# Attention weights turned by a product with a diagonal matrix of reciprocals, in place of a scaling pass and a transpose

## The chip, the cores and the metric

One core of one Trainium2 chip runs the whole program. The metric is device time in microseconds for one execution of the kernel, as the median of several runs. Lower is better.

## What is computed

Two layers of a streaming encoder for two request groups, a prompt of 512 tokens and a sample of 32 tokens, in float32. Layer 0 is a pair of gated recurrences, layer 1 a pair of attentions; each is followed by a SwiGLU block. The change lies in the attentions of layer 1. Cut to what matters:

```
def fox_attention(q, k_all, v_all, logf_all, q_start):        # 8 heads
    logits = einsum('bqhd,bshd->bhqs', qb, k_all) * hd ** -0.5
    logits = logits + cum_q - cum_k
    logits = where(key_pos <= q_pos, logits, -inf)
    p = softmax(logits, axis=-1)
    return einsum('bhqs,bshd->bqhd', p, v_all)

def dsa_attention(...):                                        # 8 query heads, 2 key heads
    # only the top keys by an indexer's score stay, the others are masked
    p = softmax(where(valid, logits, -inf), axis=-1)
    o = einsum('bqgnk,bqkgd->bqgnd', p, v_sel)
```

For each row of queries the kernel takes the maximum, the exponentials with their sum, and the reciprocal of the sum. The weights are then needed with the keys on the partitions, so that TensorE can multiply them with the values.

## The kernel before, in words

TensorE (PE) does the large products of the two layers and of the SwiGLU blocks. Each float32 weight chunk of 512 KB is loaded by SyncE's queue, split by ScalarE (ACT) into a high part (`hi`, L699) and by GpSimd (POOL) into a low part (`lo`, L617), and multiplied in three products (L1179 in most of the program). This part is laid out in a fixed order and surrounds the attention stage.

The attention stage is a hand-written pipeline over 52 groups, `groups[x]`, two for each of 26 steps `s` (NS is 13, NX is 26). A group is one head and some of its 128-query tiles. For each of the 16 heads there are three groups: tiles 0 and 1 together (128 and 256 keys), tile 2 (384 keys), tile 3 (512 keys). Four further groups hold the sample's queries, four heads at once, with 288 keys (128, 128 and 32). In blocks of 128 keys a head has 1 + 2 + 3 + 4 = 10 pieces, so that all groups together have 16 x 10 + 4 x 3 = 172 pieces.

For a group `x` the work goes round the engines:

- PE: `masks(x)` (bf16 products, L1666 to L1677) and `logits(s)` (L1692 to L1701) into a PSUM bank `lbank(x)`, one of a ring of six.
- VectorE (DVE): `maxima(x)`, L2329.
- ACT: `exps(x)`, L1002: the exponentials go to `prob[x % 4]` in SBUF, their sums to `psums`. From the fifth group on it waits until group x - 4 has been turned.
- DVE: `sums(x)`, L2336: the reciprocals `rec` of the sums, which is signalled by `at_r`.
- POOL: `attention()`, L591: it scales `prob[x % 4]` by `rec` in place, signalled by `at_p`. After some odd groups (`lo_after`) POOL also makes the low part of a weight chunk, L617.
- PE: `turn(x)`, L1713: after `at_p` it transposes the scaled weights, a piece at a time, from SBUF into `lbank(x)`, signalled by `at_t`.
- ACT (even groups, L1017 and L1021) and DVE (odd groups, L2349 and L2353): `copy_turned(s)` copies the turned weights into `pt`.
- PE: `values(s - 1)`, one step later, multiplies `pt` with the values (L1745, and L1737 for the sample).

On PE a step `s` runs in this order: half of a weight chunk's product (`half_job`, L1362, or from step 13 on `first_rows`, L1377), `turn(2s)`, `turn(2s + 1)`, `masks` of the groups of step s + 2, `values(s - 1)`, and `logits(s + 2)`. `last_rows` (L1391) takes that place near the end. PE thus has a product of another kind ahead of each pair of turns, and what it turns was scaled while it did that product.

Outside attention there are transposes of the same form (L1505, L1789, L1795) and plain float32 products with full 128 by 128 weights (L1491, L1549, L1737), which serve as measures below. In the rows, `prob` has the name `arena` for three of its four buffers and `m_only` for the fourth; `rec` is part of `small`.

The change touches the sub-function `attention()` of the POOL program and `turn(x)` of the PE program:

```
for x in range(2 * NX):                       # POOL
    pool.wait_ge(at_r, x + 1)
    ... prob[x % 4] is scaled by rec, one instruction for each tile
    ins.then_inc(at_p, 1)
def turn(x):                                  # PE
    pe.wait_ge(at_p, x + 1)
    ... pe.transpose(lbank(x), prob[x % 4] piece, ident)
    mm.then_inc(at_t, 1)
```

Of the kernel before, what the change touches and what calls it, by code (L numbers as in the profile page):

```python
# [30 lines left out]
ALU = mybir.AluOpType  # L31
ACT = mybir.ActivationFunctionType
F32 = mybir.dt.float32
# [5 lines left out]
P = 128  # L39
# [20 lines left out]
def build(nc, I, O):  # L60
# [3 lines left out]
    T = TP + TS  # L64
    KT = D // P
    NT = TP // P
# [14 lines left out]
    KS = PAST + TS  # L81
# [147 lines left out]
    with ExitStack() as ctx:  # L229
        def sb(name, shape, dt=F32):  # L230
            return ctx.enter_context(nc.sbuf_tensor(name, shape, dt))
# [3 lines left out]
        def sem(name):  # L235
            if name not in sems:
                sems[name] = ctx.enter_context(nc.semaphore(name))
            return sems[name]
# [4 lines left out]
        o_at = nc.sbuf_base  # L243
# [3 lines left out]
        idx2 = nc.alloc_sbuf_tensor_at("idx2", [P, TP], F32, offset=o_at + 4 * 4 * T)  # L247
        xs_m1 = nc.alloc_sbuf_tensor_at("xs_m1", [P, KT, TS], F32, offset=o_at + 4 * (2 * KT - 1) * T)
        parts_m1 = nc.alloc_sbuf_tensor_at("parts_m1", [P, 512], F32, offset=o_at + 4 * (2 * KT - 2) * T)
        fold = sb("fold", [P, TS])  # L250
        ident = sb("ident", [P, P])
        identb = sb("identb", [P, P], BF16)
# [157 lines left out]
        def last(u):  # L410
# [46 lines left out]
        prob = [x_area[:, 512 * r:512 * (r + 1)] for r in range(3)] + [m0_only[:, 0:512]]  # L457
# [4 lines left out]
        nmx, psums, rec = (small[:, 9 + 8 * n:17 + 8 * n].rearrange("p (r j) -> p r j", j=2) for n in range(3))  # L462
# [6 lines left out]
        at_m, at_l, at_mx, at_e, at_r, at_p, at_t, at_v, at_h, at_o = (sem(n) for n in (  # L469
            "att_masks", "att_logits", "att_max", "att_exp", "att_rec", "att_probs", "att_turned", "att_values",  # L470
            "att_hi", "att_lo"))
# [11 lines left out]
        groups, pairs_end = [], []  # L483
# [23 lines left out]
        def lbank(x):  # L507
            return ps[:, ring[x % 6], :]
# [71 lines left out]
        def _(pool):  # L580
            ch = Chain(pool, pool_s)

            def attention():

                lo_after = {min(2 * s + 5, 2 * NX - 1): [c] for s, c in hi_at.items()}
                lo_after[3] = [C_DQ[0], C_DK]
                for x in range(2 * NX):
                    pool.wait_ge(at_r, x + 1)
                    for j, (i, c, nk) in enumerate(groups[x][1] or [(NT, 0, KS)]):
                        p_ = prob[x % 4][:, c:c + nk]  # L590
                        ins = pool.tensor_scalar(p_, p_, rec[:, x % 4, j:j + 1], None, ALU.mult)  # L591
                    ins.then_inc(at_p, 1)
                    for c in lo_after.get(x, []):
                        lo(c)
# [18 lines left out]
            def lo(c, it=0):  # L613

                pool.wait_ge(hi_done, c + 1 + 4 * it)
                s = c % SLOTS
                pool.tensor_tensor(wl[:, s, :], raw[:, s, :], wh[:, s, :].bitcast(F32), ALU.subtract).then_inc(lo_done, 1)  # L617
# [45 lines left out]
            for b in range(3):  # L663

                ins = pool.affine_select(out=sel[0:96], in_=sel[0:96], compare_op=ALU.not_equal, fill=1.0, base=-32 * b,
                                         pattern=[[-1, CH], [0, P]], channel_multiplier=1)
# [5 lines left out]
            for c in range(C_M1, C_DQ[0]):  # L672
                lo(c)

                if c - LEAD in C_CK + C_CQ[0:2]:
                    k = c - LEAD
                    tile = kT[:, C_CK.index(k), :] if k in C_CK else qT[:, C_CQ.index(k), :]
                    wait_freed(pool, k)
                    pool.tensor_tensor(tile, tile, rstd[:, :], ALU.mult).then_inc(k_scaled, 1)
            attention()  # L680
            los(C_F[1], C_END)

# [475 lines left out]
        def _(pe):  # L1158
# [48 lines left out]
            for k in range(KT):  # L1207
                mm = pe.transpose(ps[:, 3, k * TS:(k + 1) * TS], xs_in[:, k * P:(k + 1) * P], ident[0:TS, 0:TS])
# [427 lines left out]
            def attention():  # L1636
# [69 lines left out]
                def turn(x):  # L1706

                    pe.wait_ge(at_p, x + 1)
                    tiles = groups[x][1]
                    n = KS if tiles is None else tiles[-1][1] + tiles[-1][2]  # L1710
                    for c in range(0, n, P):
                        m = min(P, n - c)
                        mm = pe.transpose(lbank(x)[0:m, c:c + P], prob[x % 4][:, c:c + m], ident[:, :])  # L1713
                    mm.then_inc(at_t, 1)

                def values(s):
# [40 lines left out]
                for s in range(2 * NS + 1):  # L1757
                    if s + 1 < NF:
                        half_job(s + 1)
                    for n in pieces(s, False):  # L1760
                        first_rows(n)
                    if s == 2 * NS - 1:
                        pe.wait_ge(at_o, 9)
                        for e in range(2):
                            pe.wait_ge(at_c[e], 2 * NS - 2)
                        last_rows(1, range(2), end=False)
                    if s < 2 * NS:
                        turn(2 * s)
                        turn(2 * s + 1)
                    if s in KEYS_AT:  # L1770
                        turn_key(KEYS_AT.index(s))
                    if s + 2 < 2 * NS:
                        masks(2 * s + 4)
                        masks(2 * s + 5)
                    if s == 2 * NS:
                        last_rows(1, [2], begin=False, end=False)
                    if s >= 1:
                        values(s - 1)
                    for n in pieces(s, True):
                        first_rows(n)  # L1780
                    if s + 2 < 2 * NS:
                        logits(s + 2)
# [36 lines left out]
            for i in range(NT + 1):  # L1819
                n = P if i < NT else TS  # L1820
                b, o = (4 + i // 2 * 2, (2 + i % 2) * P) if i < NT else (5, 2 * P + TS)
                mm = pe.transpose(ps[0:CH, b, o:o + n], lft[0:n, i, :], ident[0:n, 0:n])
# [670 lines left out]
```

## Time and profile before

| | |
|---|---|
| median of 3 runs | 1391.91 us (1390.61 to 1395.27) |
| the profiled execution, its own time | 1391.11 us |
| its span, first to last instruction | 1389.2 us |
| PE busy | 1374.3 us (99%) |
| DVE, ACT, POOL busy | 586.2, 559.6, 593.1 us (42%, 40%, 43%) |
| granted TensorE clock | 1.000, full speed throughout |
| attention stage | about 795 to 960 us of the span |

The profile gives the busy time of each engine and a chain of waits: the work that ended last, followed back from the last instruction. PE is TensorE's matmuls and PEld its weight loads, which overlap the matmuls. The rows of matmuls say `128*128 128x272`: rows by columns of the weights, then partitions by columns of the streamed operand. A matmul's duration in a row contains its way through the array, and matmuls overlap; the distance from one start to the next is what it takes on PE.

### The profile page before, as it was taken

How to read it: one execution, taken by the hardware profiler on the slowest of the kernel's cores; microseconds unless marked ns; L12 is line 12 of the kernel's file. 1: busy time of each engine (PE TensorE's matmuls, PEld its weight loads, DVE VectorE, ACT ScalarE, POOL GpSimd, SP SyncE). 2: the span in 40 equal slices, each digit the busy share in tenths (PEclk: the TensorE clock that was granted, in tenths of full speed). 3: DMA queues.
4: the chain of work that ended last, by engine and by line, in shares of the span. 5: the costliest groups of instructions: out<-in, count | busy, mean ns of one | idle time of the engine just before them, and what ended most of it. 6: DMA issues, size and time to landing. Idle time of an engine off the chain costs nothing.

```text
span 1389.2 us, 27274 instructions
## 1 busy us (share of the span) xinstructions
PE 1374.3 (99%) x11018; PEld 1296.2 (93%) x11022; DVE 586.2 (42%) x1072; ACT 559.6 (40%) x907; POOL 593.1 (43%) x310
## 2 busy tenths in 40 slices
PE   9999999999999999999999999999999999999998
PEld 7878899999999999999988788878999999999998
DVE  5645566554321332123425966765622122211334
ACT  6546666443421333122454354444533224321223
POOL 5322223326343435334444376564344434443442
PEclk9999999999999999999999999999999999999999
DMA  5232222423342233322332332211223322332221
GB/s 174 89 92 60 56 66 69 117 68 94 95 116 76 76 91 106 90 62 72 89 91 74 83 102 64 55 32 37 86 79 88 107 76 76 90 108 75 83 69 65
DMA packets 206118, 114.39 MB, mean 82 GB/s; under 512 B 16548, under 2 KB 200792, under 8 KB 206040
## 3 DMA queue, kind: packets, MB, share of 16 engines
q1 hardware_dynamic: 200640, 109.39, 27.7%
q10 hardware_dynamic: 5400, 3.89, 0.9%
q8 instruction: 58, 0.95, 0.3%
q14 instruction: 20, 0.16, 0.0%
HBM read 107.30 MB, written 5.96 MB: 82 GB/s over the span
## 4 chain that ended last, share of the span: by engine, by line
PE 95%; DVE 3%; issue 1%; ACT 1%; ACTq 0%; DVEq 0%; POOL 0%; POOLq 0%
PE ps L1179 70%; PE ps L1362 3%; PE ps L1437 3%; PE ps L1377 2%; PE ps L1391 2%; PE ps L1407 2%; PE ps L1701 2%; PE ps L1251 2%; DVE arena L2125 2%; PE ps L1745 2%; PE ps L1713 1%; PE ps L1491 1%; PE ps L1549 1%; PE ps L1518 1%; PE ps L1234 1%
## 5 line engine op out<-in xcount | busy, mean ns | idle before, releaser
L617 POOL TENSOR_TENSOR w_lo<-w_raw,w_hi 128x1024 fp32r<-128x1024 f32 x197 | 489.5, 2488 | 689.3 <-ACT w_hi L699 689.3
L1179 PE MATMUL ps<-x_hi,w_hi 128*128 128x272 f32 x1792 | 373.3, 289 | 2.4 <-DVE arena L2102 2.0
L1179 PE MATMUL ps<-x_hi,w_lo 128*128 128x272 f32 x1792 | 370.8, 288 | 0.0
L1179 PE MATMUL ps<-x_lo,w_hi 128*128 128x272 f32 x1792 | 369.4, 288 | 0.0
L1179 PEld LDWEIGHTS ps<-x_hi,w_hi 128*128 128x128 f32 x1792 | 281.5, 188 | 6.7 <-issue 5.8
L1179 PEld LDWEIGHTS ps<-x_lo,w_hi 128*128 128x128 f32 x1792 | 281.6, 189 | 0.0
L1179 PEld LDWEIGHTS ps<-x_hi,w_lo 128*128 128x128 f32 x1792 | 279.7, 189 | 0.0
L699 ACT ACTIVATE w_hi<-w_raw 128x1024 fp32r<-128x1024 f32 x201 | 210.4, 1051 | 156.1 <-PE ps L1179 138.5
L1179 PE MATMUL ps<-o_hi,w_hi 128*128 128x272 f32 x864 | 179.3, 289 | 0.2 <-DVE xT L1967 0.2
L1179 PE MATMUL ps<-o_hi,w_lo 128*128 128x272 f32 x864 | 178.8, 288 | 0.0
L1179 PE MATMUL ps<-o_lo,w_hi 128*128 128x272 f32 x864 | 178.2, 288 | 0.0
L1179 PEld LDWEIGHTS ps<-o_hi,w_hi 128*128 128x128 f32 x864 | 135.8, 188 | 0.8 <-issue 0.7
L1179 PEld LDWEIGHTS ps<-o_lo,w_hi 128*128 128x128 f32 x864 | 135.8, 188 | 0.0
L1179 PEld LDWEIGHTS ps<-o_hi,w_lo 128*128 128x128 f32 x864 | 134.9, 189 | 0.0
L794 ACT ACTIVATE o_hi<-arena 128x544 f32 x44 | 29.0, 659 | 197.6 <-DVE arena L2005 197.6
L1998 DVE TENSOR_TENSOR arena<-ps,rstd 128x544 f32<-128x544 f32 x44 | 31.9, 725 | 158.6 <-PE ps L1179 150.3
L790 ACT ACTIVATE arena<-arena 128x544 f32<-128x544 f32 x44 | 29.0, 660 | 169.1 <-DVE arena L1998 169.0
L2020 DVE TENSOR_TENSOR xT<-ps,xT 128x544 f32 x32 | 23.2, 725 | 162.9 <-PE ps L1179 162.9
L2005 DVE TENSOR_TENSOR arena<-arena,ps 128x544 f32<-128x544 f32 x44 | 31.7, 722 | 124.3 <-PE ps L1179 123.7
L591 POOL TENSOR_SCALAR arena<-arena,small 128x384 f32<-128x384 f32 (+4 forms) x50 | 53.9, 1090 | 58.5 <-DVE small L2336 58.5
L2008 DVE TENSOR_TENSOR o_lo<-arena,o_hi 128x544 f32 x44 | 33.1, 753 | 42.5 <-ACT o_hi L794 42.5
L2000 DVE TENSOR_TENSOR arena<-arena 128x544 f32<-128x544 f32 x44 | 33.9, 771 | 37.3 <-ACT arena L790 37.3
(332 smaller groups left out, 1728.2 us busy)
## 6 DMA issues: line engine op xcount, KB each, us to landing
w_raw<-in_ffn_w_in SPq DMA_DIRECT2D x88, 512.0 KB, 3.8
w_raw<-in_ffn_w_out SPq DMA_DIRECT2D x32, 512.0 KB, 3.7
w_raw<-in_ab_w_in SPq DMA_DIRECT2D x28, 512.0 KB, 3.9
w_raw<-in_cd_w_in SPq DMA_DIRECT2D x13, 512.0 KB, 4.0
w_raw<-in_ffn_w_out SPq DMA_DIRECT2D x16, 384.0 KB, 3.3
w_raw<-in_ab_w_out SPq DMA_DIRECT2D x8, 512.0 KB, 4.2
arena<-in_x_prompt SPq DMA_DIRECT2D x4, 512.0 KB, 7.7
w_raw<-in_cd_w_in SPq DMA_DIRECT2D x8, 256.0 KB, 5.4
```

What stands on the lines that cost most here:

```text
L591: ins = pool.tensor_scalar(p_, p_, rec[:, x % 4, j:j + 1], None, ALU.mult)
L617: pool.tensor_tensor(wl[:, s, :], raw[:, s, :], wh[:, s, :].bitcast(F32), ALU.subtract).then_inc(lo_done, 1)
L699: act.activation(wh[:, s, :], raw[:, s, :], ACT.Copy).then_inc(hi_done, 1)
L790: act.activation(fsig[:, k // 2, :], fg[:, k // 2, :], ACT.Sigmoid).then_inc(f_sig, 1)
L794: act.activation(oh[:, bass.ds(i * 2 + k // 2, 1), :], fh[:, k // 2:k // 2 + 1, :], ACT.Copy).then_inc(f_hi, 1)
L1179: mm = pe.matmul(ps[0:M, b + h, 0:HALF], w[:, s, k * M:(k + 1) * M], xs[x][:, k, h * HALF:(h + 1) * HALF], start=(begin and k == ks[0] and ...
L1362: mm = pe.matmul(ps[:, 7, 0:HALF], w[:, c % SLOTS, k * P:(k + 1) * P], (xh, xl)[x][:, k, h * HALF:(h + 1) * HALF], start=(k == 0 and a == ...
L1437: mm = pe.matmul(ps[:, 4 + i, 0:N], (xh, xl)[x][:, k, i * P:(i + 1) * P], w[:, s, kk * N:(kk + 1) * N], start=(k == 0 and a == 0), stop=(k ...
L1998: dve.tensor_tensor(two(fgk), pair(g), two(rstd[:, :]), ALU.mult).then_inc(frees(g), 1)
L2000: dve.tensor_tensor(fgk, fgk, fsig[:, k, :], ALU.mult).then_inc(f_mul, 1)
L2005: dve.tensor_tensor(two(fh[:, k, :]), two(fgk), pair(u), ALU.mult).then_inc(frees(u), 1)
L2008: dve.tensor_tensor(ol[:, hid, :], fh[:, k:k + 1, :], oh[:, hid, :].bitcast(F32), ALU.subtract)\
```

## The change

The scaling pass over the weights goes. POOL makes instead, for each tile of a group, a 128 by 128 diagonal matrix of the reciprocals, by scaling the identity `ident` with `rec` (L593 of the changed kernel). There is a ring of two groups of two matrices, so POOL also waits on `at_t` until group x - 2 has been turned. PE multiplies the unscaled weights with the diagonal matrix, as a float32 product (L1714 of the changed kernel), in place of the transpose. The matrices lie in the last row of `o_lo`, which is written by the last pair of heads only.

```
+        diag = nc.alloc_sbuf_tensor_at("diag", [P, 2, 2, P], F32, offset=o_at + 4 * (2 * KT - 1) * T)
@@ POOL, attention()
                 for x in range(2 * NX):
                     pool.wait_ge(at_r, x + 1)
-                    for j, (i, c, nk) in enumerate(groups[x][1] or [(NT, 0, KS)]):
-                        p_ = prob[x % 4][:, c:c + nk]
-                        ins = pool.tensor_scalar(p_, p_, rec[:, x % 4, j:j + 1], None, ALU.mult)
+                    if x >= 2:
+                        pool.wait_ge(at_t, x - 1)
+                    for j in range(len(groups[x][1] or [NT])):
+                        ins = pool.tensor_scalar(diag[:, x % 2, j, :], ident[:, :], rec[:, x % 4, j:j + 1], None, ALU.mult)
                     ins.then_inc(at_p, 1)
@@ PE, turn(x)
                     pe.wait_ge(at_p, x + 1)
-                    tiles = groups[x][1]
-                    n = KS if tiles is None else tiles[-1][1] + tiles[-1][2]
-                    for c in range(0, n, P):
-                        m = min(P, n - c)
-                        mm = pe.transpose(lbank(x)[0:m, c:c + P], prob[x % 4][:, c:c + m], ident[:, :])
+                    for j, (i, c0, nk) in enumerate(groups[x][1] or [(NT, 0, KS)]):
+                        for c in range(c0, c0 + nk, P):
+                            m = min(P, c0 + nk - c)
+                            mm = pe.matmul(lbank(x)[0:m, c:c + P], prob[x % 4][:, c:c + m], diag[:, x % 2, j, :], start=True, stop=True)
                     mm.then_inc(at_t, 1)
```

The order of the work stays as it was on every engine. On POOL, in the middle of the attention stage (from the sample groups of the first attention into the second), the program before has these rows; `[waits ...]` names the semaphores, `att_rec` is `at_r`:

```order
L591 TENSOR_SCALAR arena<-arena,small 128x288 [waits att_rec] x2
L617 TENSOR_TENSOR w_lo<-w_raw,w_hi 128x1024 [waits hi_done]
L591 TENSOR_SCALAR arena<-arena,small 128x128 [waits att_rec]
L591 TENSOR_SCALAR arena<-arena,small 128x256
L591 TENSOR_SCALAR m_only<-m_only,small 128x128 [waits att_rec]
```

The same place in the changed program, with `att_turned` for `at_t`:

```order
L593 TENSOR_SCALAR diag<-ident,small 128x128 [waits att_turned,att_rec] x4
L619 TENSOR_TENSOR w_lo<-w_raw,w_hi 128x1024 [waits hi_done]
L593 TENSOR_SCALAR diag<-ident,small 128x128 [waits att_turned,att_rec]
L593 TENSOR_SCALAR diag<-ident,small 128x128
L593 TENSOR_SCALAR diag<-ident,small 128x128 [waits att_turned,att_rec]
```

The number of POOL's instructions is the same (16 x 4 + 4 = 68), each is now 128 columns wide, and every group's first one stands behind a second wait.

## Rows read from the trace of the kernel before

**Rows 1.** The page: span, engines, granted clock, and the chain of waits.

```profile
span 1389.2 us, 27274 instructions
PE 1374.3 (99%) x11018; PEld 1296.2 (93%) x11022; DVE 586.2 (42%) x1072; ACT 559.6 (40%) x907; POOL 593.1 (43%) x310
PEclk9999999999999999999999999999999999999999
...
PE 95%; DVE 3%; issue 1%; ACT 1%; ACTq 0%; DVEq 0%; POOL 0%; POOLq 0%
```

**Rows 2.** Busy time by stretch: PE, PEld, DVE, ACT, POOL, clock, DMA.

```profile
795.00:960.00 165.00, 164.59 (x1421) 135.38 (x1424) 105.81 (x291) 73.94 (x199) 103.32 (x81) 1.00 0.24 65
```

**Rows 3.** The instructions of three lines: count, shortest/median/longest ns, first and last start.

```profile
L1713 PE MATMUL ps<-ident,arena x128: 270/272/329, 806.2 to 953.6; 128*128 128x128 f32 x124, 128*32 128x128 f32 x4
L1713 PE MATMUL ps<-ident,m_only x44: 272/273/273, 812.6 to 954.0; 128*128 128x128 f32 x44
...
L1745 PE MATMUL ps<-arena x320: 272/273/324, 814.2 to 956.9; 128*64 128x128 f32 x160
...
L1549 PE MATMUL ps<-arena x80: 267/275/377, 99.7 to 254.6; 128*128 128x128 f32 x64, 32*32 32x128 f32 x16
```

**Rows 4.** Timeline, a pair of turns: start, us, engine, line.

```profile
884.00 0.82 PE L1713 MATMUL ps<-ident,arena 128*128 128x128 f32 x6
```

**Rows 5.** The chain of waits in two steps: start, us on the chain.

```profile
944.53 0.65 PE ps L1713 x6
...
953.44 0.87 PE ps L1713 x8
```

**Rows 6.** Timeline, plain float32 products with 128 by 128 weights.

```profile
945.45 0.61 PE L1737 MATMUL ps<-arena 128*128 128x128 f32 x4
```

**Rows 7.** Timeline of L1549 after a pause, cut after 7 matmuls, and after 10.

```profile
102.08 1.05 PE L1549 MATMUL ps<-arena 128*128 128x128 f32 x7
...
102.08 1.49 PE L1549 MATMUL ps<-arena 128*128 128x128 f32 x10
```

**Rows 8.** PEld's idle time in the stage: waiting line, for what, us, times, longest.

```profile
PEld ps L1362 <- issue: 6.9, 13, 0.8
PEld ps L1745 <- issue: 5.0, 21, 0.4
PEld ps L1377 <- issue: 4.0, 10, 0.8
PEld ps L1701 <- issue: 2.5, 15, 0.2
PEld ps L1377 <- DVE xT L2321: 2.4, 4, 0.8
...
PEld ps L1713 <- issue: 0.5, 1, 0.5
```

**Rows 9.** POOL in the stage by shape: busy us, mean ns, idle before.

```profile
L617 POOL TENSOR_TENSOR w_lo<-w_raw,w_hi 128x1024 fp32r<-128x1024 f32 x13 | 30.8, 2372 | 0.0
L591 POOL TENSOR_SCALAR arena<-arena,small 128x512 f32<-128x512 f32 x11 | 17.1, 1564 | 17.2 <-DVE small L2336 17.2
...
L591 POOL TENSOR_SCALAR arena<-arena,small 128x128 f32<-128x128 f32 x11 | 6.7, 605 | 22.1 <-DVE small L2336 22.1
```

**Rows 10.** Timelines around steps 12 and 13: DVE, POOL, PEld.

```profile
883.40 0.17 DVE L2336 RECIPROCAL small<-small 128x2 f32<-128x2 f32 x1 [0.64 <-ACT m_only L1002]
...
884.35 1.70 POOL L591 TENSOR_SCALAR m_only<-m_only,small 128x128 f32<-128x128 f32 x2
...
883.88 0.65 PEld L1713 LDWEIGHTS ps<-ident,arena 128*128 128x128 f32 x6
...
886.94 0.31 PEld L1713 LDWEIGHTS ps<-ident,arena 128*128 128x128 f32 x3 [0.55 <-issue]
```

**Rows 11.** Timelines at the last pair of turns: POOL, then PE.

```profile
951.96 1.57 POOL L591 TENSOR_SCALAR m_only<-m_only,small 128x512 f32<-128x512 f32 x1
...
953.71 0.60 PE L1713 MATMUL ps<-ident,m_only 128*128 128x128 f32 x4
```

## The prediction

> **What bounds the kernel now.** I read the page first: PE is busy 1374.3 of 1389.2 us, it has 95% of the chain of waits, and its clock is full in all 40 slices [rows 1]. Busy PE alone proves little, as matmuls overlap, so I took the attention stage apart, where the change lies. There PE is busy 164.59 of 165.00 us, DVE 105.8, POOL 103.3 and ACT 73.9 [rows 2]; the chain of waits in that stretch stays on PE from step to step, and the turns of L1713 are links of it, 0.65 us for six pieces and 0.87 us for eight [rows 5]. Next I asked whether PE waits for anyone there: the idle times ahead of its weight loads name another engine for 2.4 us in four places (L1377, for DVE), and the larger ones, L1362, L1745, L1377 and L1701 with 18.4 us together, are put down to issue, in pieces of 0.2 to 0.8 us where the shape of the weights changes [rows 8]. PE waits once, for 0.5 us, ahead of a turn. So the stage is bound by PE, and whatever is added to a turn lengthens the program by as much, unless it falls into those small gaps.
>
> **The turns.** L1713 has 124 + 4 + 44 = 172 matmul records [rows 3], and the loops make 172 pieces: a transpose is one record. What it takes is the distance between starts, not its 272 ns. From the chain that is 0.87 / 8 = 0.109 us [rows 5]; from the timeline, (0.82 - 0.27) / 5 = 0.110 us [rows 4]. All turns now take 172 x 0.109 = 18.7 us.
>
> The change makes each a plain float32 product. How such a product shows is seen in L1745: it has 320 records [rows 3] for the 16 x 10 = 160 products that its loops issue, so each is two weight loads and two matmuls. L1549 agrees: 8 heads x 4 tiles are 32 products with 128 by 128 weights, and there are 64 records [rows 3]. What one record takes with 128 by 128 weights and 128 streamed columns, the shape of the turns, I take from four records of L1737 that follow a product of equal weight shape: (0.61 - 0.275) / 3 = 0.112 us [rows 6], where 0.275 us is the duration of the last of them. L1549 after a pause gives the same, once its first distance is set apart: seven records in 1.05 us are six distances; less the last record's 0.275 us they sum to 0.775 us, which is 5 x 0.112 and a first one of 0.215 [rows 7]. So after a pause the second weight load of the pair isn't hidden, and costs 0.10 us once.
>
> A piece hence goes from 0.109 to 2 x 0.112 = 0.224 us, 0.115 us more. For 172 pieces: **19.8 us**. Bounds: if a record took the transpose's 0.109 the term would be 18.7 us. If all 26 pairs of turns paid the 0.10 us of a start after a pause, 2.6 us would come on top; I take none of it, since nearly every pair follows a product with 128 by 128 weights (L1362, L1377 or L1391), whose loads run ahead, and keep it for the range.
>
> [...]
>
> **The four pieces of 32 columns.** The sample's groups end in a piece with 128 by 32 weights. As transposes they stand in line without a gap. For plain products a change of shape costs: in L1549 the two 32-column records behind eight wide ones bring the row from about 1.16 (1.05 and one distance of 0.11) to 1.49 us, 0.33 where two distances are 0.22 [rows 7], and the way back to wide weights costs a similar gap and the first distance of 0.215. I take 0.3 us for each: **1.2 us**, and 0 to 2 us as bounds.
>
> **POOL's instructions.** Before, 68 scalings of 128 to 512 columns, from 0.605 us to 1.564 us [rows 9]; after, 68 of 128 columns. POOL is relieved of about 30 us (by the counts of all shapes some 73 us before, 68 x 0.61 = 41 us after). That is worth nothing: PE has not waited for it. The narrowest place is the last pair, where POOL ends at 951.96 + 1.57 = 953.53 and PE starts at 953.71 [rows 11]; there is no stall to win back there.
>
> **POOL's new wait.** Group x may only be prepared when group x - 2 has been turned, and a weight chunk's low part (2.37 us, 13 times in the stage [rows 9]) is queued behind it; ACT, PE and the load queue depend on those low parts only several steps later, so a step's delay there costs nothing. For the turns the tightest place is step 13, whose pair comes 886.94 - 883.88 = 3.06 us after that of step 12 [rows 10]; the mean distance is (953.6 - 806.2) / 25 = 5.9 us [rows 3]. The reciprocals of groups 26 and 27 are there at 883.57, before the pair of step 12 ends, so the new wait decides. In the changed kernel, from the start of step 12's pair: its first group is turned after 2 x 3 x 0.112 + 0.17 = 0.84 us, POOL makes two diagonals (1.2 us), then two more (1.2 us), and is ready at 3.3 us. PE comes to group 26 at 3.06 + 0.7 = 3.8 us and to group 27 at 4.4 us. So 1.1 us are left and I cost this wait at nothing. Its cover is the product ahead of each pair.
>
> **What follows a turn.** ACT and DVE copy each group later by 0.35 to 0.9 us in its step, but `values` takes the copies one step on, and masks into that bank come later still. The four waits of L1377 for DVE (2.4 us) are behind other work of DVE and stay; -2.4 us is kept as a bound, in case a longer turn lets DVE catch up.
>
> **Sum.** 19.8 + 1.2 = 21.0 us on the profiled execution's own 1391.11 us gives 1412.1 us. The median of the runs is 0.8 us above that execution; I take **1412.5 us**. A difference under 0.3% (4 us) can't be told from none here.
>
> **The rivals.**
> - *The longer turns fall into gaps* (not slower). If the 18.4 us of issue gaps and the 2.4 us of waits [rows 8] were time in which PE waits for a semaphore of ACT or DVE, then 20.8 of the 21 us would be absorbed and the time be 1391 us. It decides from the point at which the gaps behind the turns shrink as the turns grow. For it: the sum is of that size. Against it: the gaps stand at changes of weight shape, are as long in each step, and the largest lie ahead of weights that were ready long before. The same time comes out if a product with a diagonal were issued as one record at the transpose's pace; against that stand the records of L1745 and L1549. Chance 0.05.
> - *POOL's ring of two becomes the bound.* Between pairs POOL has up to 4 x 0.61 + 2.37 = 4.8 us of work [rows 9] and now can't run ahead by more than two groups. Where a pair comes sooner after the one before, PE would wait. If each of the eleven steps with a low part lost 0.7 us, the time would be 1412.5 + 8 = 1420 us. Against it: 1.1 us are left at the tightest step, and the low part is queued behind the diagonals, not ahead of those of its step. Chance 0.04.
> - *Weight loads lie open.* If every record of the new product took the 0.215 us of a first one, the turns would take 344 x 0.215 = 74 us, 55 more than before: 1446 us. For it: two loads of 128 by 128 for each piece. Against it: the inner distances of 0.112 us in two lines [rows 6, 7]. Chance 0.04.
> - [...] Chance 0.03.
>
> **How the numbers follow.** My forecast has 0.84. Its own bounds: 18.7 us with no gaps and the four waits gone, 1391.9 + 18.7 - 2.4 = 1408; 19.8 + 2.6 + 2 = 24.4 us, 1416.5 with the median 0.2 above its own; with a microsecond on either side for the median of the runs the range is 1407 to 1418 us, which leaves out the rivals and so 0.16 and a little more. Slower by over 0.3%: 0.95. Within 0.3%: 0.04. Faster: 0.01.
>
> **What would show it.** In the changed kernel's profile L1714 should have 344 matmul records in place of 172, and the chain should give about 1.34 us for a pair of six pieces and 1.79 us for one of eight. L593 should take about 0.6 us for each of 68, and PE should have no wait for it. The attention stage should grow from 165 to 186 us and nothing else should move. I am wrong if L1714 has 172 records, if the gaps ahead of L1745 and L1701 shrink, if PE's waits name POOL's L593, or if the distances within L1714 are near 0.2 us.

## The result, and the profile after

The changed kernel takes **1411.24 us** in the median of 5 executions (1410.54 to 1412.36), the kernel before 1391.91 us (5 executions, 1390.61 to 1395.27); the ratio is 1.0133 with a 95% interval of 1.0117 to 1.0149. The change costs 19.3 us by the medians, and 20.3 us by the spans of the two profiled executions.

The page of the changed kernel, the rows that answer to [rows 1]:

```profile
span 1409.5 us, 27672 instructions
PE 1394.8 (99%) x11194; PEld 1316.4 (93%) x11194; DVE 586.9 (42%) x1072; ACT 559.7 (40%) x907; POOL 560.3 (40%) x310
PEclk9999999999999999999999999999999999999999
PE 95%; DVE 2%; issue 1%; ACT 1%; ACTq 0%; DVEq 0%; POOL 0%; POOLq 0%
```

PE's busy time grew by 20.5 us, as much as the span; DVE and ACT kept theirs, and POOL lost 33 us that nobody had waited for. Whose work the new time is, is seen in the product's line, which answers to the first two of [rows 3], and in POOL's:

```profile
L1714 PE MATMUL ps<-diag,arena x256: 270/275/377, 806.4 to 973.4; 128*128 128x128 f32 x124, 128*32 128x128 f32 x4
L1714 PE MATMUL ps<-diag,m_only x88: 275/275/275, 813.8 to 974.3; 128*128 128x128 f32 x88
```

```profile
L593 POOL TENSOR_SCALAR diag<-ident,small 128x128 f32<-128x128 f32 x68 | 40.7, 607 | 108.0 <-PE ps L1714 67.6
```

256 + 88 = 344 records stand where 172 were. The first turn starts at 806.4 us, 0.2 us later than before, the last group's 20.3 us later (974.3 against 954.0): 20.1 us of the loss lie between them. The first start itself differs by more than 0.2 us from profile to profile (805.8 us in e5, 807.1 in e6), so that a span alone says nothing of a few tenths. In the chain of waits, four pairs of turns (start, us on the chain), to be read against [rows 5]:

```profile
850.01 1.34 PE ps L1714 x12
...
885.91 1.78 PE ps L1714 x16
...
892.90 1.76 PE ps L1714 x12
...
896.96 1.53 PE ps L1714 x12
```

A pair of six pieces takes 1.34 us where it took 0.65, one of eight 1.78 where it took 0.87. That is 0.11 us more for each piece. The third row is a pair of the sample's groups, with two pieces of 32 columns in it, the fourth the pair of step 13, behind products of another shape; it took 0.81 us before.

The waits ahead of the weight loads in the stage answer to [rows 8], below them POOL's own:

```profile
PEld ps L1364 <- issue: 6.9, 13, 0.8
PEld ps L1746 <- issue: 5.1, 21, 0.4
PEld ps L1379 <- issue: 4.0, 10, 0.8
PEld ps L1703 <- issue: 3.0, 18, 0.2
PEld ps L1379 <- DVE xT L2322: 2.4, 4, 0.8
...
PEld ps L1714 <- issue: 0.9, 3, 0.5
```

```profile
POOL diag L593 <- PE ps L1714: 67.6, 19, 6.2
POOL diag L593 <- DVE small L2337: 39.5, 9, 7.3
```

These gaps on PE are as long as they were, or a little longer (3.0 for 2.5 us and 0.9 for 0.5 us); they absorbed nothing. A small part was absorbed elsewhere, by other transposes that stand right behind some pairs of turns. Those of the first pair, on the chain before and after:

```profile
806.99 0.53 PE ps L1789 x4
```

```profile
807.92 0.44 PE ps L1790 x4
```

Six steps (0, 1, 3, 4, 9 and 10) have such a row that is about 0.1 us shorter now, 0.6 us in all. What it waits for is named in only two of them before, DVE's L2309; e7 names it in all six. PE waits for no diagonal. It is POOL that now waits for PE, 67.6 us in 19 places, at its new wait for group x - 2, and that costs nothing as long as the diagonals are ready in time.

### The profile page after: what moved, and what is told of

Same layout as the page of the kernel before. It is cut to its first block, busy times and chain, and to the rows that moved or that the text cites. A ratio compares the mean times of both kernels' runs of the same rounds, so it can differ in the third digit from the quotient of the medians.

```text
span 1409.5 us, 27672 instructions
## 1 busy us (share of the span) xinstructions
PE 1394.8 (99%) x11194; PEld 1316.4 (93%) x11194; DVE 586.9 (42%) x1072; ACT 559.7 (40%) x907; POOL 560.3 (40%) x310
## 4 chain that ended last, share of the span: by engine, by line
PE 95%; DVE 2%; issue 1%; ACT 1%; ACTq 0%; DVEq 0%; POOL 0%; POOLq 0%
PE ps L1181 69%; PE ps L1364 3%; PE ps L1439 3%; PE ps L1714 3%; PE ps L1379 2%; PE ps L1393 2%; PE ps L1409 2%; PE ps L1703 2%; PE ps L1253 2%; DVE arena L2126 2%; PE ps L1746 2%; PE ps L1493 1%; PE ps L1551 1%; PE ps L1520 1%; PE ps L1236 1%
## 5 line engine op out<-in xcount | busy, mean ns | idle before, releaser
L593 POOL TENSOR_SCALAR diag<-ident,small 128x128 f32<-128x128 f32 x68 | 40.7, 607 | 108.0 <-PE ps L1714 67.6
```

The costliest lines, as they stand in the source:

```text
L593: ins = pool.tensor_scalar(diag[:, x % 2, j, :], ident[:, :], rec[:, x % 4, j:j + 1], None, ALU.mult)
```

## The experiments

The times of the kernel before, taken again beside each group of experiments, have medians of 1392.71, 1393.67 and 1392.2 us. They mix executions some of which are 2 to 5 us longer than the others, of which the last section speaks; differences of 2 us are to be read with that in mind.

### e1: POOL's half alone

```
-  mm = pe.matmul(lbank(x)[0:m, c:c + P], prob[x % 4][:, c:c + m], diag[:, x % 2, j, :], start=True, stop=True)
+  mm = pe.transpose(lbank(x)[0:m, c:c + P], prob[x % 4][:, c:c + m], ident[:, :])
```

> The change's POOL half alone: POOL makes the diagonals and waits for group x - 2, but PE transposes the unscaled weights with the identity, as in the kernel before (the scaling by the reciprocals is left out). Theory (PE's two records for each piece are the whole cost): as the kernel before, 1391 to 1393 us, and L1714 has 172 records. Rival (POOL's new wait or the diagonals cost time): 1395 us or more, with PE waiting for L593.

Measured: 1390.96 us, ratio to the kernel before 0.9993 (0.9981 to 1.0006), 172 records, and no wait of PE for L593. POOL's half costs nothing and wins nothing, though POOL waits 72.4 us for PE in it.

### e2: PE's half alone

```
(the kernel before)
-  mm = pe.transpose(lbank(x)[0:m, c:c + P], prob[x % 4][:, c:c + m], ident[:, :])
+  mm = pe.matmul(lbank(x)[0:m, c:c + P], prob[x % 4][:, c:c + m], ident[:, :], start=True, stop=True)
```

> The change's PE half alone: POOL scales the weights as in the kernel before, PE multiplies them with the identity as a plain float32 product. Theory: as the changed kernel, 1410 to 1413 us, with 344 records at 0.112 us. Rival (POOL's part): 1391 to 1395 us.

Measured: 1410.96 us, ratio 1.0131 (1.0113 to 1.0149), 344 records, 1.34 and 1.78 us for pairs on the chain. That is the whole loss, without a diagonal and without the new wait. What is multiplied with what doesn't matter. That it is a float32 product and not a transpose does.

### e3: each transpose twice

```
(the kernel before)
   for c in range(0, n, P):
       m = min(P, n - c)
-      mm = pe.transpose(...)
+      for _ in range(2):
+          mm = pe.transpose(...)
```

> The kernel before with each of the 172 transposes issued twice into the same place. Theory (PE bounds the stage, nothing is absorbed): 172 x 0.109 = 18.7 us more, 1410 to 1412 us. Rival (gaps and waits of PE in the stage absorb part of a longer turn): less than 15 us more. It also sets a second transpose beside the second record of a product: these are 0.109 and 0.112 us.

Measured: 1410.78 us, ratio 1.0135 (1.0116 to 1.0154); pairs take 1.31 and 1.75 us. A second transpose costs nearly what the second record of a product does. This run also had 0.57 of the clock between 900 and 904 us, which adds 1.7 us of its own (0.43 x 4). Without that it would lie at about 1409 us, 18 us above the 1391.11 us of the profiled kernel before. The stage thus absorbs 0.6 to 0.7 us of the 18.7 expected, in the transposes behind the turns (0.44 us for the first four here too).

### e4: each diagonal three times

```
   for j in range(len(groups[x][1] or [NT])):
+      for _ in range(2):
+          ch.link(pool.tensor_scalar(diag[:, x % 2, j, :], ident[:, :], rec[...], None, ALU.mult))
       ins = pool.tensor_scalar(diag[:, x % 2, j, :], ident[:, :], rec[...], None, ALU.mult)
```

> The changed kernel with each diagonal made three times on POOL, each waiting for the one before, so that POOL takes about 1.85 us for a matrix in place of 0.61. Theory (the ring of two has 1.1 to 1.8 us to spare at the tightest pair and 2 to 6 us elsewhere): PE now waits at some nine of the 52 groups, 0.3 to 3 us each, 11 us in all: about 1422 us, longest wait at group 27. Rival (POOL is never near the path): 1411 us. Rival (it is already the bound in the changed kernel): each added microsecond of POOL shows, up to 68 x 1.2 = 84 us more.

Measured: 1436.23 us, 25 us more than the changed kernel, not 11. The number and the sizes of the waits were roughly right, their sum was low: 17.0 us where 11 were expected. Below are first the sum, from the waits, and then groups 26 and 27 on the timeline, of which 27 was expected to wait longest, and does.

```profile
PEld ps L1716 <- POOL diag L595: 17.0, 10, 3.2
```

```profile
907.07 0.74 PEld L1716 LDWEIGHTS ps<-diag,arena 128*128 128x128 f32 x6 [1.53 <-POOL diag L595]
911.00 1.35 PEld L1716 LDWEIGHTS ps<-diag,m_only 128*128 128x128 f32 x6 [3.19 <-POOL diag L595]
```

The rest was not in the expectation at all. Busy time by stretch (PE, PEld, DVE, ACT, POOL, then the granted clock):

```profile
904.00:910.00 6.00, 3.09 (x28) 1.90 (x26) 3.43 (x11) 3.19 (x8) 5.44 (x10) 0.94 0.35 86
910.00:920.00 10.00, 8.77 (x32) 7.63 (x34) 0.98 (x4) 0.60 (x2) 6.74 (x9) 0.50 0.12 34
920.00:930.00 10.00, 10.00 (x72) 8.31 (x73) 5.88 (x17) 2.68 (x9) 3.11 (x6) 0.85 0.10 20
```

PE waited for half of the 6 us up to 910, and then its clock was granted at 0.50 for all of the next 10 us. In the five stretches of the stage where the clock is short of full, the part not granted sums to about 10 us; with 17.0 us of waits that is 27, against 26.2 us between the two spans. So the margin of POOL in the changed kernel is real but finite: in e4, which breaks it, PE lost 17.0 us in waits and about 10 us more in clock.

### e5: a ring of four

The diagonals get a second place, in the last row of `o_hi`, and POOL waits for group x - 4.

```
-  if x >= 2:
-      pool.wait_ge(at_t, x - 1)
+  if x >= 4:
+      pool.wait_ge(at_t, x - 3)
```

> The changed kernel with diagonals for four groups in place of two, so that POOL waits for group x - 4. Theory: 1410 to 1412 us, no change, since POOL isn't waited for. Rival (the ring of two costs time): below 1409 us.

Measured: 1411.39 us, span 1408.8 us. POOL's wait for PE is gone (it now waits 105.7 us for the reciprocals alone), and the time isn't. The ring of two costs nothing. (One of its four executions took 1414.94 us, with a mean clock of 0.996; the last section comes back to it.)

### e6: the product in one record

```
-  diag = nc.alloc_sbuf_tensor_at("diag", [P, 2, 2, P], F32, ...)
+  diag = nc.alloc_sbuf_tensor_at("diag", [P, 2, 2, P], F32R, ...)
+  probr = [... F32R tensors over the four places of prob ...]
-  ins = act.activation(prob[x % 4][:, c:c + nk], lbank(x)[:, c:c + nk], ACT.Exp, ...)
+  ins = act.activation(probr[x % 4][:, c:c + nk], lbank(x)[:, c:c + nk], ACT.Exp, ...)
-  mm = pe.matmul(..., prob[x % 4][:, c:c + m], diag[:, x % 2, j, :], ...)
+  mm = pe.matmul(..., probr[x % 4][:, c:c + m], diag[:, x % 2, j, :], ...)
```

> The changed kernel with the exponentials and the diagonals written as float32r, the rounded form that the weight chunks have, so that a product should be one record (the weights are rounded). [...] Rival (the cost isn't the number of records): near 1411 us.

Measured: 1393.34 us in the median of 10 (1389.9 to 1394.91), ratio 0.9999 (0.9985 to 1.0012), with 172 records: a float32r product is one record here too, as it is in L1377 of the kernel before (192 records for the 16 x 12 products of its loops). With one record to a piece the product with a diagonal costs no more than the transpose: the loss is the number of records. On the chain a pair takes 0.62 or 0.84 us, a little less than the transposes' 0.65 and 0.87:

```profile
840.34 0.84 PE ps L1719 x8
846.49 0.62 PE ps L1719 x6
```

The distance within a pair is 0.112 us for most of the records, as it is for a plain float32 record, and 0.06 us only behind the first one and behind two of the sample's short pieces, whose loads are short too (112 ns where 192 are usual). The timeline of e6, cut after one and after two records, shows it (two records end 0.33 us after the first start; less the second one's 0.275 us its start comes 0.06 us behind the first), and the same place of the changed kernel has none so short (0.39 - 0.275 = 0.11 us):

```profile
840.17 0.22 PE L1719 MATMUL ps<-diag,probr 128*128 128x128 f32 x1
...
840.17 0.33 PE L1719 MATMUL ps<-diag,probr 128*128 128x128 f32 x2
```

```profile
842.75 0.27 PE L1714 MATMUL ps<-diag,arena 128*128 128x128 f32 x1
...
842.75 0.39 PE L1714 MATMUL ps<-diag,arena 128*128 128x128 f32 x2
```

The load of a pair's first record runs ahead, during the product before it: in e6 it starts 0.12 us ahead of its matmul (840.05 against 840.17), the next one 0.06 us (840.18 against 840.23). The first distance is 0.06 us in float32r and 0.11 in plain float32 (0.16 and 0.21 in step 13's pair); from the second on both are 0.11. Why float32r stays at 0.11 from then on is seen in a place of the kernel before where only one column is streamed, the sums of squares at the end (timeline, PEld):

```profile
1377.26 1.14 PEld L1861 LDWEIGHTS ps<-ones,arena 128*128 128x128 f32 x10
```

Eight loads of 128 by 128 and two of 128 by 32 take 1.14 us, with one column to stream for each. Up to the second of the wide ones the row lasts 0.32 us, up to the seventh 0.87: one load of 128 by 128 float32 weights takes (0.87 - 0.32) / 5 = 0.11 us, though a single column streams. The changed kernel's loads start 0.11 us ahead of their matmuls (842.76 against 842.87), where 0.06 is enough in e6. So I read a plain float32 record with 128 columns as bound twice over, by its load and by its stream, at 0.11 us each; in e6, where the stream alone is shorter, the later distances stay at 0.112.

### e7: the transpose itself in float32r

The kernel before, with POOL writing the scaled weights as float32r and an identity in that form.

```
-  ins = pool.tensor_scalar(p_, p_, rec[:, x % 4, j:j + 1], None, ALU.mult)
+  ins = pool.tensor_scalar(probr[x % 4][:, c:c + nk], p_, rec[:, x % 4, j:j + 1], None, ALU.mult)
-  mm = pe.transpose(lbank(x)[0:m, c:c + P], prob[x % 4][:, c:c + m], ident[:, :])
+  mm = pe.transpose(lbank(x)[0:m, c:c + P].bitcast(F32R), probr[x % 4][:, c:c + m], identr[:, :])
```

> The kernel before with POOL writing the scaled weights as float32r, and PE transposing them in that form. [...]

Measured: 1390.37 us in the median of 10 (1389.17 to 1391.01), ratio 0.9976 (0.9966 to 0.9985). A pair takes 0.46 or 0.63 us on the chain, 0.08 us a piece, where the float32 transposes take 0.65 or 0.87 us, 0.109 a piece.

```profile
839.25 0.63 PE ps L1720 x8
845.20 0.46 PE ps L1720 x6
```

Over the 172 pieces that should give 5 us, and 2.6 us of it for the 86 up to the end of step 13's turns. These end 1.6 us ahead of the kernel before. The missing microsecond lies in the transposes right behind the turns, which now start before DVE has made what they read. PEld waits 1.4 us for it in the six steps named above, three of them here:

```profile
PEld ps L1796 <- DVE arena L2316: 0.6, 3, 0.2
```

The turns of step 14 then start 1.6 us behind the kernel before (897.95 against 896.39). Where these 3.2 us went, by stretch:

```profile
885.00:890.00 5.00, 4.93 (x33) 3.64 (x30) 3.84 (x13) 3.37 (x9) 2.01 (x2) 0.99 0.00 0
890.00:896.00 6.00, 6.00 (x20) 4.04 (x20) 1.54 (x4) 0.54 (x2) 2.78 (x2) 0.50 0.24 65
896.00:900.00 4.00, 4.00 (x40) 3.66 (x42) 3.53 (x11) 1.79 (x5) 2.36 (x2) 0.91 0.16 38
```

The granted clock was 0.50 for the 6 us of the middle row, 3 us lost. All ten executions have a mean clock of 0.997 to 0.999 over the span. In e6 to e9 the attention weights are in float32r, the form of the `hi` parts, beside which the kernel keeps a low part for what they leave out; how far that changes the numbers was not measured.

### e8, e9, e10: a dense piece moved to keep the clock

e8 is the kernel of e7, e10 the kernel before, each with one piece of the output projection at another place of step 13; e9 shifts all eleven.

```
e8, e10:
-  BEFORE_AT = [14, 15, 16, 17, 18, 19, 20, 21, 22, 23, 24]
-  AFTER_AT = [13, 15, 17, 19, 22]
+  BEFORE_AT = [13, 14, 15, 16, 17, 18, 19, 20, 21, 22, 23, 24]
+  AFTER_AT = [15, 17, 19, 22]
e9:
-  BEFORE_AT = [14, 15, 16, 17, 18, 19, 20, 21, 22, 23, 24]
+  BEFORE_AT = [13, 14, 15, 16, 17, 18, 19, 20, 21, 22, 23]
```

> The kernel of e7 with one quarter piece of the output projection (first_rows, 1.7 us of dense products) moved in step 13 from behind the sample's values to ahead of the turns, where step 13 has none. In the profile of e7 the clock is granted at half from about 890 to 897 us, behind the sample's values, and the time that the shorter turns win is lost there. Theory (the clock falls because of what PE does in the 7 us ahead, sparse products with 64 and 32 rows or columns): the dense piece in that stretch keeps the clock at 1.000, and the 5 us show: 1385 to 1387 us. Rival (the fall has another cause, or the stretch stays too sparse): 1389 to 1391 us, clock 0.998.

> As e8, but with all eleven early pieces (BEFORE_AT) moved one step ahead, 13 to 23 in place of 14 to 24, so that step 13 has a dense piece ahead of the turns and one behind the values. Theory: as e8, 1385 to 1387 us, clock 1.000 around 890 us, unless the last steps, which now have none, bring a fall of their own. Rival: 1389 to 1391 us.

> The kernel before with the same one piece moved as in e8. Its executions lie at 1390.5 to 1391.1 us with a mean clock of 1.000 and at 1392 to 1395.5 us with 0.997 to 0.999, mixed. Theory (the second kind has the half clock behind the sample's values in step 13): all executions now near 1390.6 us. Rival (other cause): both kinds stay.

Measured: e8 1388.3 us (6 executions, 1388.04 to 1389.41), ratio 0.997 (0.9958 to 0.9983), mean clock 1.000 in all of them. e9 1394.93 us, ratio 1.0015 (1.0004 to 1.0025), clock 0.996 to 0.999. e10 1394.56 us, ratio 1.0012 (1.0001 to 1.0023), clock 0.997 to 1.000.

Around step 13 e8 and e10 read as follows (a timeline row of e8, then a stretch of e8, then one of e10):

```profile
886.81 0.36 PE L1384 MATMUL ps<-o_hi,w_hi 128*128 128x272 f32 x1 [1.12 <-DVE o_lo L2369]
```

```profile
890.00:896.00 6.00, 6.00 (x41) 4.77 (x40) 2.89 (x8) 2.15 (x6) 2.94 (x3) 1.00 0.25 69
```

```profile
895.00:899.00 4.00, 4.00 (x15) 2.36 (x15) 1.85 (x3) 1.27 (x5) 0.10 (x1) 0.57 0.51 131
```

In e8 the clock stays full and the shorter transposes show, less 1.12 us of a new wait: the moved piece needs the low part of an attention output that DVE has only then made. So e8 ended at 1388.3 and not at the 1385 to 1387 expected. It beats both kernels, by 3.9 us against the median of the kernel before beside it and by 2.3 us against the best execution of it (1390.57). e7 does so by its median (3.3 us), but its median lies only 0.2 us below the best execution of the kernel before beside it (1390.59).

The same move in e10, with float32 transposes, did the opposite of what was expected: its profile has the half clock, six of its ten executions have a mean clock of 0.997 or 0.998, and about 1 us of the same new wait comes on top. In e9 the half clock came too, from 898.6 us, but for 3.4 us only, half as long as in e7, and yet e9's span is 4.2 us longer than e7's. That was mostly waits. Beside the one of e8, PE stands still for 2.3 us behind L1708 in step 13, as the piece ahead of step 14's turns is now one further on and needs a low part that DVE has only then made. It waits another 1.8 us in step 24, which has no piece any more to fill that time, and its first turn already starts 0.9 us later than e7's. The rows are from the chain and from the waits:

```profile
895.64 1.11 PE ps L1708 x4
...
898.63 0.30 DVE o_lo L2374
...
899.07 3.06 PE ps L1384 x12
```

```profile
PEld ps L1752 <- DVE o_lo L2374: 1.8, 1, 1.8
```

A dense piece ahead is thus not a rule by which the clock can be kept; in these three kernels one kept it and two did not.

### e11: the short pieces widened

```
-  mm = pe.matmul(lbank(x)[0:m, c:c + P], prob[x % 4][:, c:c + m], diag[:, x % 2, j, :], ...)
+  mm = pe.matmul(lbank(x)[:, c:c + P], prob[x % 4][:, c:c + P], diag[:, x % 2, j, :], ...)
```

> The changed kernel with the four 32-column pieces of the sample's groups widened to 128 columns of weights (the 96 further rows are written and not read), so that no weight shape changes within a pair. In the changed kernel the chain gives 1.76 us for the two sample pairs of six pieces where others of six have 1.34. Theory (the shape change costs it): 1.34 us for these pairs too, 0.8 us less in all. Rival (the sample's pieces cost more for another reason): 1.7 us stays.

Measured in one execution: span 1408.4 us, 1.1 less than the changed kernel's, and on the chain:

```profile
892.00 1.34 PE ps L1714 x12
...
895.53 1.53 PE ps L1714 x12
```

The pair of the sample's groups went from 1.76 to 1.34 us. Step 13's pair kept its 1.53: there it is the start behind weights of another shape that costs (its first distance is 0.21 us in both kernels, the other pairs' 0.11). So the change of weight shape has a price in a plain float32 product, 0.21 us for each short piece within the pair, and none in a transpose (0.66 us for the sample's pair before, as for others of six). The masks behind a sample's pair, 0.43 us in the changed kernel, take 0.33 here, so that the four short pieces cost 1.0 us in all.

## Why the prediction was right

**What bounds the stage.** As said: PE. e3 put 18.7 us of other PE work there and 18 of it showed; the gaps of [rows 8] are of the same length after the change. The rival of absorption, which had 20.8 us disappear, is out. The prediction took the waits for another engine to be those of L1377 alone. The transposes behind the turns wait too, for 0.1 us in each of six steps, and this 0.6 us was absorbed.

**Two records for each piece at 0.112 us.** As said: 344 records, 0.112 us from start to start. The term of 19.8 us was measured as 0.68 us more for each pair of six pieces and 0.91 for one of eight, 0.113 to 0.114 for a piece, so 19.5 us for 172. e2 shows this term alone to be the whole change, e6 that it vanishes with the second record.

**The start after a pause.** I took none of the 26, and one pair paid it. Step 13's, which stands behind products with 64 rows, took 1.53 us where 1.34 are usual, but it had paid 0.81 for 0.65 before as well, so that the addition is 0.03 us.

**The four short pieces.** Predicted 1.2 us, measured 4 x 0.21 = 0.84 us in the pairs and 0.2 us behind them, 1.0 us (e11). The 0.3 us holds for the two short pieces that stand in the middle of a pair, with wide ones behind them: the four distances around one sum to 0.75 us where four of 0.112 are 0.45. The other two end their pair, where no wide weights of a turn follow, and cost 0.2 us each.

**POOL.** Relief of 30 us predicted and worth nothing; 33 us measured and worth nothing (e1). The new wait was costed at nothing with 1.1 us to spare at group 27; in the changed kernel POOL ends at about 896.2 us what PE asks for at 897.55, so 1.3 us were left. e5 and e1 show the wait to be free, e4 where it would not be.

**Sum.** 21.0 us predicted, 20.3 us between the profiled spans. The turns take 20.4 us more on the chain, 0.6 is absorbed behind them, 0.2 is added by the masks behind the short pieces, and 0.25 us arises ahead of the first turn, in which executions differ anyway. That the last two fill what was absorbed is luck. One thing about the base I did not see: some of its executions are 2 to 5 us longer, so that by the medians the loss is 17.6 us (against 1393.67) to 19.3 us (against 1391.91), and 20.3 us between two executions with the full clock through the whole stage.

**The rivals that fell.** Open weight loads: the distances are 0.11 us in all but 13 of the 318 distances within a pair, and these 13 stand beside a change of shape. A plain float32 product took 0.112 x 2 / 0.109 = 2.05 times what a transpose took; a larger factor, to which 0.03 of the chances went, no run shows.

## What to carry to other kernels

Where PE bounds a stage, an operation taken from an idle engine and folded into a product costs what the product adds (20.3 us here, for 33 us of POOL's time): count records and distances between starts, not durations, and look for the same shape elsewhere in the trace. Here a float32 transpose was one record and a float32 product two, at almost the same distance, so turning by a product with a diagonal cost double; with operands in float32r it was one record again (e6). If an experiment wins less than its rows say, look at the granted clock of each stretch before looking for a wait (e7 lost 3 us that way).

## What had not been expected

**A clock that falls by itself.** The executions of the kernel before are of two kinds. Of the 13 beside e1 to e3, the five at 1390.51 to 1392.56 us have a mean clock of 1.000, and the six at 1394.39 to 1395.33 us have 0.997 to 0.999. Its profile shows the first kind; of the second there is none, so that where its clock falls is taken from other kernels. In the profiles that have a fall in step 13 or just behind it the clock is granted at 0.50 for about 6.8 us (e6, e7) or 3.4 us (e3, e9, e10), from a point within the sample's values or at their end, in e9 4.7 us behind them. In e7 the fall comes at 889.88 us. In the 7.1 us ahead of it PE had turned, multiplied with 64 or 32 rows or columns, and its weight loads had paused at each change of shape (PEld busy 5.23 of 7.11 us), while a dense product had run without a break ahead of that (PEld 3.07 of 3.07 us). That alone doesn't make a fall: in e8, with a dense product and 1.12 us of waiting in that stretch, PEld is busy for less of it, 4.71 us, and the clock stays at 1.00. The e10 rows, on the chain, show the price, 2.01 us for four matmuls of L1701 that take 1.06 at the full clock, and 2.23 us for twelve of L1377 that take 1.70:

```profile
895.51 2.01 PE ps L1701 x4
897.51 2.23 PE ps L1377 x12
```

The fall doesn't account for all of the difference. A mean clock of 0.999 leaves room for 1 to 2 us, and it also counts falls in the last microseconds of the program (e1's profile has 3.4 us of half clock from 1380.7 us). Yet one of the six longer ones, 1394.83 us, has 0.999, and e10 has one of 1394.46 us with 1.000. In e6 and e10, which are both of the longer kind, the first turn already starts 0.9 us later than in the kernel before, at full clock. What that is stays open.

The changed kernel hardly has the fall: its five executions have 0.999 and 1.000, and e2's four too. Neither the number of records nor the time at which step 13 comes explains that. e3 has 344 records and reaches step 13 within 1.2 us of e2, and its profile has the fall and its four executions 0.998. What differs between the two is that e3's records are transposes and e2's are products. Nor is the protection sure: one of e5's four executions, with the same products, has 0.996 and 1414.94 us. That products keep the clock where transposes don't fits these few executions, but it was not tried on its own. One moved piece made a difference as large: e8 has a mean clock of 1.000 in all six executions, e7 0.997 to 0.999 in all ten.

**A transpose in float32r takes 0.08 us a piece**, where float32 takes 0.109 and the product in float32r 0.105 (0.84 us for eight). The matmul's own duration is shorter as well, 247 ns in the median against 272. What sets it is open. It is shorter than a load alone takes in a product (0.11 us, L1861), and the weight load in a transpose is recorded with 140 ns (e7, and the kernel before) against 192 in a product (e6, and the changed kernel). The first two distances of a pair, whose loads start 0.12 and 0.06 us ahead, are 0.06 us; the later ones are 0.085, with loads that start 0.085 us apart and 0.04 ahead, which points to the load here too.
